# Gathering tokens for two experts at a time, and router logits with the router's weights stationary

### What does this kernel compute?

```python
def moe_swiglu(x2, router_w, router_b, w1, w3, w2):
    logits = (x2 @ router_w).astype(jnp.float32) + router_b.astype(jnp.float32)
    top_val, top_idx = lax.top_k(logits, TOP_K)          # 2 of 8
    gates = jax.nn.softmax(top_val, axis=-1).astype(x2.dtype)
    ...
    def expert_block(args):
        tok_b, e_b = args
        xb = x2[tok_b]
        return swiglu(xb, w1[e_b], w3[e_b], w2[e_b])     # 1024 -> 3584 -> 1024
    ...
    y = y_blk.reshape(P, D) * buf_g[:, None]
    return jnp.zeros((T, D), x2.dtype).at[buf_tok].add(y)
```

### What does the change do?

The tokens of two experts are gathered together: 256 columns of `Pall` move instead of 128, the result takes four banks instead of two, and the gathers behind experts 0, 2, 4 and 6 fall away. The order of the banks is counted by pairs of experts. `xg_hi` and `xg_lo` hold 256 slots, and each expert takes its half of them. The slots of experts 0 and 1 are both made before the first gather. For the logits the router's weights (8 columns) are now stationary and all 256 tokens move; the 8 x 256 result is copied to SBUF and turned by two small matmuls. Four of the sixteen transposes of tokens are issued ahead of that. The second pass keeps gathers of 128 slots.

```diff
...
+PAIR_OUTS = 2 * (2 * FC + 4) + 4
...
     p.out("logit")
+    p.out("logit_cols")
     p.out("nsum", N_MOE)
     p.out("rank")
-    for j in range(2):
+    for j in range(4):
         p.out("xg", j)
...
+    def where(self, e, n):
+
+
+        if self.before:
+            at = self.o + n
+            return at % NB, e * MOE_OUTS + at + 1, e * (MOE_OUTS // NB) + at // NB
+        at = self.o + e // 2 * PAIR_OUTS + e % 2 * (2 * FC + 4) + n
+        return at % NB, at + 1, at // NB
+
...
+    def xg_banks(self):
+        return range(2 if self.before else 4)
+
+    def gathers(self, e):
+        return self.before > 0 or e % 2 == 1 and e < EXPERTS - 1
+
+    def slots(self, e):
+
+        return slice(0, CAP) if self.before or e % 2 == 0 else slice(CAP, 2 * CAP)
...
-        xg_hi, xg_lo = [part_at(n, n + 1024).rearrange("p (k t) -> p k t", k=KD) for n in (24624, 25648)]
+        xg_hi, xg_lo = tiles(part_at(24624, 26672)), tiles(part_at(2048, 4096))
...
+        def gathered_tiles(x, part_, j):
+
+            return part_[:, 2 * j:2 * j + 2, :] if x is main else part_[:, 4 * j:4 * j + 4, 0:CAP]
+
+        def gathered_of(x, bank_):
+            return O[bank_][:, :].rearrange("p (k t) -> p k t", k=2 if x is main else 4)
...
             b = bank("logit")
             for k in range(KD):
                 pe.wait_ge(u_route, k + 1)
-                for m in range(TT):
-                    mm = pe.matmul(b[:, 8 * m:8 * m + 8], hT[:, k, m * P:(m + 1) * P], wr[:, k, :],
-                                   start=(k == 0 and m == 0), stop=(k == KD - 1), skip_group_check=True)
+                mm = pe.matmul(b[0:EXPERTS, 0:T], wr[:, k, :], hT[:, k, :], start=(k == 0), stop=(k == KD - 1))
+            mm.then_inc(bank_full, 1)
+
+            def turned_tokens(j):
+                for c in range(4):
+                    m, k = j // 2, 4 * (j % 2) + c
+                    mm = pe.transpose(S[:, j, c * P:(c + 1) * P], hT[:, k, m * P:(m + 1) * P], ident)
+                mm.then_inc(htok_turned, 1)
+
+            turned_tokens(0)
+            b = bank("logit_cols")
+            evacuated(pe, "logit")
+            for m in range(TT):
+                mm = pe.matmul(b[:, 8 * m:8 * m + 8], work[0:EXPERTS, m * P:(m + 1) * P], ident[0:EXPERTS, 0:EXPERTS],
+                               start=True, stop=True)
             mm.then_inc(bank_full, 1)
             b = bank("nsum", N_MOE)
             pe.wait_ge(sq_sum, N_MOE + 1)
             for m in range(TT):
                 mm = pe.matmul(b[:, m:m + 1], sq[:, 0, m * P:(m + 1) * P], ones[:, 0:1], start=True, stop=True)
             mm.then_inc(bank_full, 1)
-            for j in range(4):
-                for c in range(4):
-                    m, k = j // 2, 4 * (j % 2) + c
-                    mm = pe.transpose(S[:, j, c * P:(c + 1) * P], hT[:, k, m * P:(m + 1) * P], ident)
-                mm.then_inc(htok_turned, 1)
+            for j in range(1, 4):
+                turned_tokens(j)
...
+            def gather_two(part_, b, j, slots, first, last):
+                for c in range(2):
+                    k = 2 * j + c
+                    for m in range(TT):
+                        mm = pe.matmul(b[:, c * T:(c + 1) * T], part_[:, m, k * P:(k + 1) * P], Pall_r[:, m, slots],
+                                       start=(first and c == 0 and m == 0), stop=(last and c == 1 and m == 1),
+                                       skip_group_check=True)
+                return mm
+
             def gather(x, e):
 
-                for j in range(2):
-                    o = x.next_xg(j)
-                    pe.wait_ge(x.bank_free[o % NB], e * (MOE_OUTS // NB) + o // NB)
-                    gather_from(htok_hi, O[o % NB], j, bass.ts(e + 1, CAP), True, False)
-                    gather_from(htok_lo, O[o % NB], j, bass.ts(e + 1, CAP), False, True).then_inc(x.bank_full, 1)
+                for j in x.xg_banks():
+                    bank_, _, free = x.where(e, x.next_xg(j))
+                    pe.wait_ge(x.bank_free[bank_], free)
+                    if x is main:
+                        slots = slice((e + 1) * CAP, (e + 3) * CAP)
+                        gather_two(htok_hi, O[bank_], j, slots, True, False)
+                        gather_two(htok_lo, O[bank_], j, slots, False, True).then_inc(x.bank_full, 1)
+                    else:
+                        gather_from(htok_hi, O[bank_], j, bass.ts(e + 1, CAP), True, False)
+                        gather_from(htok_lo, O[bank_], j, bass.ts(e + 1, CAP), False, True).then_inc(x.bank_full, 1)
 
             def first_gather(x, n_pass):
                 pe.wait_ge(picks, 2 * n_pass - 1)
                 pe.wait_ge(htok_hi_ready, 4)
-                for j in range(2):
+                for j in x.xg_banks():
                     o = x.first_xg(j)
                     if o >= NB:
                         pe.wait_ge(x.bank_free[o % NB], o // NB)
-                    gather_from(htok_hi, O[o % NB], j, slice(0, CAP), True, False)
-                for j in range(2):
+                    if x is main:
+                        gather_two(htok_hi, O[o % NB], j, slice(0, 2 * CAP), True, False)
+                    else:
+                        gather_from(htok_hi, O[o % NB], j, slice(0, CAP), True, False)
+                for j in x.xg_banks():
+                    if x is main:
+                        pe.wait_ge(htok_ready, 3 + j // 2)
+                        gather_two(htok_lo, O[x.first_xg(j) % NB], j, slice(0, 2 * CAP), False, True).then_inc(x.bank_full, 1)
+                        continue
                     pe.wait_ge(htok_ready, 3 + j)
                     gather_from(htok_lo, O[x.first_xg(j) % NB], j, slice(0, CAP), False, True).then_inc(x.bank_full, 1)
...
-                    if n == FC - 1 and (x is again or e < EXPERTS - 1):
+                    if n == FC - 1 and x.gathers(e):
...
-            def gathered_half(x, e, j, o):
-                act.wait_ge(x.bank_full, e * MOE_OUTS + o + 1)
-                act.activation(xg_hi[:, 4 * j:4 * j + 4, :], O[o % NB][:, :].rearrange("p (k t) -> p k t", k=4), ACT.Copy)\
-                   .then_inc(x.xg_hi, 1)
+            def gathered_part(x, j, bank_, full):
+                act.wait_ge(x.bank_full, full)
+                act.activation(gathered_tiles(x, xg_hi, j), gathered_of(x, bank_), ACT.Copy).then_inc(x.xg_hi, 1)
...
+            b = filled(dve, "logit")
+            dve.tensor_copy(work[0:EXPERTS, 0:T], b[0:EXPERTS, 0:T]).then_inc(freed("logit"), 1)
             last_sums(N_MOE)
             evacuated(dve, "nsum", N_MOE)
             step(dve.reciprocal(rcol[:, :], rcol[:, :]))
             L, top, m_, c_, f1, f2, picked, gate, rank, left = [lg[:, n, :, :] for n in range(10)]
-            b = filled(dve, "logit")
+            b = filled(dve, "logit_cols")
             dve.scalar_tensor_tensor(L[:, 0, :], b[:, 0:8], rcol[:, 0:1], vec("router_b"), ALU.mult, ALU.add)
             dve.scalar_tensor_tensor(L[:, 1, :], b[:, 8:16], rcol[:, 1:2], vec("router_b"), ALU.mult, ALU.add)\
-               .then_inc(freed("logit"), 1)
-            evacuated(dve, "logit")
+               .then_inc(freed("logit_cols"), 1)
+            evacuated(dve, "logit_cols")
             for m in range(TT):
...
-            def all_slots():
-                for e in range(1, EXPERTS):
+            def all_slots(first):
+                for e in range(first, EXPERTS):
                     last = slots_of(e)
...
-            slots_of(0).then_inc(picks, 1)
+            slots_of(0)
+            slots_of(1).then_inc(picks, 1)
             for j in range(4):
                 c = slice((j % 2) * 512, (j % 2 + 1) * 512)
                 dve.wait_ge(htok_hi_ready, j + 1)
                 dve.scalar_tensor_tensor(htok_lo[:, j // 2, c], S[:, j, :], rcol[:, j // 2:j // 2 + 1], htok_hi[:, j // 2, c],
                                          ALU.mult, ALU.subtract).then_inc(htok_ready, 1)
             first_gathered(main)
-            all_slots()
+            all_slots(2)
             for e in range(EXPERTS):
...
```

More of the change, by code:

```diff
@@ L241, in make_plan @@
     p.released += [None] * (EXPERTS * MOE_UNITS)
-    p.n_o += EXPERTS * MOE_OUTS - 2
+    p.n_o += EXPERTS // 2 * PAIR_OUTS - 4
     p.n_acc += EXPERTS * FF1
@@ L340, in __init__ @@
         self.hidT_ready = sem(f"hidT_ready{tag}")
+    def where(self, e, n):
[4 more added lines that the diff above has]
+        return at % NB, at + 1, at // NB
     def w(self, which, n):
-        return self.o + 2 * n + which + (4 if n else 0)
-    def comb(self, j):
-        return self.o + 2 + j
+        return 2 * n + which + (4 if n else 0)
     def next_xg(self, j):
-        return self.o + MOE_OUTS - 2 + j
+        return 2 * FC + 4 + j
+    def xg_banks(self):
[4 more added lines that the diff above has]
+        return slice(0, CAP) if self.before or e % 2 == 0 else slice(CAP, 2 * CAP)
     def first_xg(self, j):
@@ L355, in last_comb @@
     def last_comb(self, j):
```

(98 more changed lines are left out.)

### What did one profiled run look like?

How to read it: one execution, slowest core, us unless ns; L and a number is a source line. 1 busy time by engine, 2 the same in 40 slices (tenths; PEclk the granted TensorE clock), 3 DMA queues, 4 the chain that set the end, 5 groups by cost and what they waited for, 6 DMA issues and landing times.

```text
span 2840.1 us, 44022 instructions
## 1 busy us (share of the span) xinstructions
PE 2786.7 (98%) x18336; PEld 2545.9 (90%) x18336; DVE 2102.9 (74%) x2437; ACT 1674.2 (59%) x2022; POOL 66.5 (2%) x68
## 2 busy tenths in 40 slices
PE   7999999999999999999999999999999999999998
PEld 7999999999999998888888888888889998789998
DVE  6567686655567677999999999999977563735764
ACT  4466554444466555777778777787854343444443
POOL 1000200002000200000000000000000000000000
PEclk9999999999999998999999999999999999999999
DMA  7444455555444455999999999999955586224552
GB/s 269 152 146 149 163 183 204 180 192 178 153 145 149 164 208 195 357 362 353 364 343 376 342 357 361 353 366 342 369 196 191 184 182 185 75 75 163 178 183 85
DMA packets 93431, 651.17 MB, mean 229 GB/s; under 512 B 10308, under 2 KB 13508, under 8 KB 15145
## 3 DMA queue, kind: packets, MB, share of 16 engines
q1 hardware_dynamic: 91616, 643.93, 64.1%
q10 hardware_dynamic: 1608, 4.34, 0.5%
HBM read 646.80 MB, written 1.44 MB: 228 GB/s over the span
## 4 chain that ended last, share of the span: by engine, by line
PE 89%; DVE 5%; ACT 2%; DMA 1%; issue 1%; POOL 1%; ACTq 0%; SPq 0%; DVEq 0%
PE O L868 12%; PE O L869 12%; PE O L870 12%; PE O L1275 7%; PE O L1277 7%; PE O L1276 7%; PE S L1302 4%; PE S L1299 4%; PE S L1305 4%; PE O L840 3%; PE S L869 2%; PE S L868 2%; PE S L870 2%; PE O L1032 2%; DVE parts L2062 2%; PE O L1222 1%
## 5 line engine op out<-in xcount | busy, mean ns | idle before, releaser
L868 PE MATMUL O<-parts,parts 128*128 128x256 f32 x3360 | 954.6, 284 | 27.4 <-DVE parts L2062 21.5
L869 PE MATMUL O<-parts,parts 128*128 128x256 f32 x3360 | 947.9, 282 | 0.0
L1445 ACT ACTIVATE parts<-ring 128x1024 fp32r<-128x1024 f32 x492 | 517.5, 1058 | 654.6 <-PE O L870 516.9
L2512 DVE TENSOR_TENSOR parts<-ring,parts 128x1024 fp32r<-128x1024 f32 x672 | 815.0, 1223 | 79.3 <-ACT parts L1768 33.5
L1768 ACT ACTIVATE parts<-ring 128x1024 fp32r<-128x1024 f32 x672 | 711.1, 1061 | 207.9 <-PE O L1277 139.3
L2062 DVE TENSOR_TENSOR parts<-ring,parts 128x1024 fp32r<-128x1024 f32 x396 | 488.5, 1240 | 386.7 <-ACT parts L1445 386.0
L870 PE MATMUL O<-parts,parts 128*128 128x256 f32 x2592 | 732.9, 283 | 0.0
L868 PEld LDWEIGHTS O<-parts,parts 128*128 128x128 f32 x3360 | 641.3, 191 | 40.7 <-DVE parts L2062 17.9
L869 PEld LDWEIGHTS O<-parts,parts 128*128 128x128 f32 x3360 | 638.8, 190 | 0.5
L870 PEld LDWEIGHTS O<-parts,parts 128*128 128x128 f32 x2592 | 495.5, 191 | 0.0
L1275 PE MATMUL O<-parts,parts 128*128 128x512 f32 x896 | 352.0, 393 | 1.5 <-issue 1.5
(11 more groups left out here) (330 smaller groups left out, 3202.0 us busy)
## 6 DMA issues: line engine op xcount, KB each, us to landing
ring<-in_moe_w SPq DMA_DIRECT2D x336, 1024.0 KB, 5.0
ring<-in_ffn_w SPq DMA_DIRECT2D x108, 1024.0 KB, 4.8
ring<-in_w_in SPq DMA_DIRECT2D x96, 1024.0 KB, 4.9
ring<-in_w_kv SPq DMA_DIRECT2D x16, 1024.0 KB, 7.3
ring<-in_w_out SPq DMA_DIRECT2D x12, 1024.0 KB, 4.9
ring<-in_w_br_rg SPq DMA_DIRECT2D x8, 1024.0 KB, 5.0
ring<-in_w_br_xa SPq DMA_DIRECT2D x8, 1024.0 KB, 5.0
ring<-in_w_br_ml SPq DMA_DIRECT2D x8, 1024.0 KB, 4.8
```

What stands on the lines that cost most here:

```text
L868: pe.matmul(out, hi, x_hi, start=start, stop=False, skip_group_check=True)
L869: pe.matmul(out, hi, x_lo, start=False, stop=False, skip_group_check=True)
L1445: act.activation(part(h, "w_hi"), half_of_unit(h), ACT.Copy).then_inc(w_hi, 1)
L2512: dve.tensor_tensor(moe_w["w_lo"][h % NWE], ring[:, u % NS, (h % 2) * 1024:(h % 2 + 1) * 1024], moe_w["w_hi"][h % NWE], ALU.subtract).then ...
```

### How fast was the old version?

| what | before |
|---|---|
| median of 3 runs | 2838.72 us (2837.5 to 2842.48) |
| the profiled execution | 2841.86 us |
| its span | 2840.1 us |
| TensorE (PE) matmuls | 2786.7 us busy (98%) |
| VectorE (DVE) | 2102.9 us (74%) |
| ScalarE (ACT) | 1674.2 us (59%) |
| chain that ended last | PE 89%, DVE 5%, ACT 2% |
| HBM read | 646.80 MB |

### What was predicted before the run?

TensorE was taken to set the pace inside the experts, with nothing hiding its gathers. From 2838.7 us, 13.2 came off for gathers and 2.1 went back for routing: 2827.6 us, range 2822 to 2834 us.

### Did it help?

The edit hardly moved the run time (-0.22%).

The changed kernel takes 2835.16 us (median of 16 runs, 2831.25 to 2837.02); beside it the kernel before takes 2840.63 us (16 runs, 2834.8 to 2845.86). The ratio is 0.9978, with a 95% interval of [0.9972, 0.9984]: about 5.5 us faster. That is under half of the gain that was forecast, and just outside the forecast range.

The account below looks back on a forecast made before the run.

Parts of the forecast that it names:

- The gathers: In the experts, seven later gathers of 3.5 us (24.6) become three of 3.8 us (11.4): 13.2 us less.
- packing four banks into one go: After a gather, VectorE and ScalarE turn the same elements into parts, four banks in one go; no wait expected.
- The routing: Before the first expert, routing and the first gather get longer: 2.1 us given back.
- sums that wait behind the new copy on VectorE: In the routing, VectorE's last sums come about 1.2 us later, behind the copy of the logits.
- a second expert's slots: Before the first gather, making the slots of two experts adds 0.4 us.
- a first gather at the lower clock: The first gather already runs slow, 6.55 us for 32 matmuls; 256 columns may cost 0.5 us more in all.
- The step that failed: The sum over the whole kernel: 2838.7 - 13.2 + 2.1 = 2827.6 us, from gathers and routing alone.
- The strongest counter-case: In the experts, DMA can't deliver weights faster; TensorE waits about 1 us at three packed gathers: 2844 us; slower: chance 0.03.

### Why the forecast gain shrank

**Main cause.** To make room for 256 slots, the change moved the low parts of the gathered tokens from column 25648 of the on-chip arena to column 2048. These are stationary operands of the experts' first products (tokens times `w1` and `w3`), and the 2,688 matmuls of those then start 231.0 ns apart instead of 226.9. Moved alone, in the kernel before, the low parts made the kernel slower by the ratio 1.0031 [1.0018, 1.0045] (2851.93 us against 2842.16), and the experts by 10.3 us (1007.40 against 997.11). With the parts of every second expert put back to their old places, the gathers of two kept, those experts ran at 227 ns and the others at 231 ns, and the kernel took 2830.78 us; with the same layout and all low parts at 2048 and 3072 it took 2836.24. The step between feature tiles is not the cause: in that second kernel it is 128 columns instead of 256, and the starts were as far apart as in the changed kernel.

**The gathers: right, in mechanism and in size.** The prediction took a matmul with 256 columns moving for nearly as cheap as one with 128 and expected seven gathers of 3.5 us to become three of 3.8, 13.2 us less. The trace has 24.64 us in seven gathers before and 11.50 in three after: 13.1 us less. It also said that packing four banks into one go would make nobody wait. VectorE makes the four low parts in one run of 2.51 us without a gap.

**The routing: within 0.3 us, in part perhaps by luck.** Forecast was 2.1 us more, from sums that wait behind the new copy on VectorE, a second expert's slots, and a first gather at the lower clock. From first logits matmul to first product it is 24.71 us after 22.84, 1.9 us more; the first gather and its hand-over account for 0.5 us of it (8.50 us after 8.01), the predicted figure. But that stretch ran 14.2 us at clock 0.5 before and only 10.2 us after, which the prediction did not foresee, and with the same routing and 17.1 us at that clock another kernel (128 columns between feature tiles) took 26.17 us. With as much time at clock 0.5 as before the routing would, by an estimate, have lost up to 2 us more, half of those 4 us.

**The step that failed.** The sum had no term for the first products. It counted the matmuls and columns of the gathers and took the experts' remaining time, almost 1,000 us, as untouched, although the diff has a line that gives their stationary operand another place. That term measures +10.3 us, with the low parts moved alone. In the experts the profiled pair shows 13.1 us less for the gathers, 10.3 more for the place, and by an estimate some 1.4 less because 2.9 us less of the stretch ran at clock 0.5 instead of 1.0 (1.2 and 2.4 GHz; counting half of that time as lost): 4.2 us less, where 997.11 - 992.97 = 4.1 are seen.

**The strongest counter-case did not come.** It had TensorE waiting for weights in the experts, as the DMA engines were at a share of 0.95. In the changed kernel TensorE's matmuls of the first products show no idle time from 1100 to 2190 us, and ScalarE is never kept waiting there by a transfer, only by TensorE. The loss came from inside TensorE's own stream of matmuls.

**What these terms do not explain.** By its own parts, the change would have brought some 13.1 - 10.3 - 1.9 = 0.9 us. The measured 5.5 us hold more, so a second, unforeseen gain hides a part of the miss. The profiled pair says where it arose there: a stretch of 400 matmuls near 2380 us, which waits for late transfers of weights, took 63.46 us after 70.25 before. TensorE was idle in it for 4.6 us before and not at all after, and 3.4 us of it ran at clock 0.5 before and none after. With the old logits it took 70.25 us, 70.07 (low parts moved), 67.07 (gathers of two), 64.39 (one spare result that does nothing useful) and 64.61 us (four of them); with the new logits 63.46 to 63.59 in all five kernels that have them. The new logits alone start the experts 1.5 us later and yet gave 2837.95 us against 2840.02. But each of these lengths is from one execution, and with one spare result the median moved by only 0.9 us (ratio 0.9998 [0.9989, 1.0007]), although its stretch was 5.9 us shorter. So how much of the 5.5 us this stretch brings in a median execution, and what sets it, stays open.

The granted clock is a second candidate, not separated from the first. Its mean over an execution is 0.991 for the kernel before (averaged over each set of 19 to 23 executions) and 0.993 for the changed kernel (over 16). By an estimate from these, 0.002 of 2840 us is at most 5.7 us. Within one set of the kernel before, executions at 0.990 took 2844.1 us on average and those at 0.992 2837.5. What sets this clock the runs don't show. The loss from the place isn't a matter of the clock: with the low parts moved it was 0.992, above that of before.

The Trainium skill, page "TensorE: Matmul & The Clock Gate", section "Step-by-step: what each phase is for", says that the array has two independent SBUF read ports, and that loading the next tile's weights doesn't take bandwidth from the running matmul. The trace agrees that loads overlap matmuls: the loads of the first products have a median of 188 ns before and after, in matmuls that start 227 to 236 ns apart. Still the distance between those starts grew when the stationary operand was moved, and the records don't show whether a read was held up.

### What carries over to other kernels?

A gather or a selection by matmul should move more than 128 columns at a time: here 256 columns cost 0.12 us where 128 cost 0.11. Beyond that there was nothing to win here, as 512 columns cost 0.23 us in the first products. When a change makes room for a bigger tile, treat the new place of each operand that TensorE reads in its innermost loop as part of the change: compare the distance between starts, to the nanosecond, before and after, and try the old place alone. And before a difference of a few microseconds is credited to an edit, lay the two traces end to end by the same matmuls and look whether it arises where the edit is, and whether the medians move by as much as the two profiled executions do.

### What did the runs show of the hardware?

- The distance between starts of matmuls with 512 columns moving depended on the place of the stationary operand. With high parts at arena column 24624 and low parts at 25648 it was 227 ns; with low parts at 2048, 3072 or 5120 (and the high parts at 24624, 25648 or 28720) it was 228, 229 and 236 ns; with high parts at 2048 and low at 24624, 235, 230 and 235 ns. It was the same in every feature tile and every expert. The place of the moving operand, which goes around six buffers, made no difference that could be seen. Why it is so stays open; a place between 5120 and 24624 wasn't tried. All places of the set at 227 ns start 48 columns past a multiple of 1,024, as those of the moving operand do, and in every slower set one part lies at a multiple of 1,024, so these runs can't tell a region of the memory from an offset.
- Neither the column number nor that offset is a rule alone. In the feed-forward network behind the experts, in the kernel before, the stationary weights go around three pairs of places (high and low parts at 6144 and 18944, at 34352 and 19968, at 35376 and 20992). At clock 1.00, 24 matmuls with 256 columns moving took 2.83, 2.83 and 2.88 us in turn there, from 2109.50 to 2118.04 us and so on to 2212 us; the slow ones are those of the third pair, whose offsets from a multiple of 1,024 are the same as the second's.
- The weight loads themselves kept their 188 ns, and no record shows a wait. Such a loss is only seen in the starts and, here, in the mean of the matmul (398 against 390 ns).
- A transfer-bound stretch took between 63.5 and 70.3 us in one execution each of ten kernels that are the same there and differ only over 280 us upstream. How much of this is from one execution to the next wasn't measured.
